# An order of steps of its own for the first block of a decoder trunk, and another PSUM bank for its inverse-root row

## The edit

The first block gets tables of its own (`FIRST_BEHIND`, `FIRST_ACT`, `FIRST_DVE`, `FIRST_POOL`), which now also hold its weight splits (`whole`, `part`), the row sums (`row`) and the bias rows. Its `inv` job, for the second block, moves on TensorE from behind the fourth piece of z7 to behind the fourth of z5, no longer waits for `q`, and writes PSUM bank G0 instead of the side bank. On VectorE all eight input scalings come ahead of `q`, `alpha`, `kp` and the shift `zs6`; `beta` comes behind `zs6`. On GpSimd `kappa` comes last. The tables of the other blocks, the tail, `MIX` and `FIN_HEAD` are set anew as well: in the later blocks `inv` moves from behind the first piece of z5 to behind its fifth, and the guess from z4's third to z5's third. No arithmetic is added or removed.

```diff
-BEHIND = [((2, 4), "lora0"), ((3, 5), "lora1"), ((4, 4), "lora2"), ((5, 0), "lora3"), ((5, 0), "inv"), ((6, 1), "norm")]
-PRE_STEPS = [step for i in range(len(PRE_F)) for r in range(PIECES) for step in [(f"z{i}", r)] + [(job, 0) for at, job in BEHIND if at == (i, r)]] + [("end", 0)]
+BEHIND = [((2, 4), "lora0"), ((3, 5), "lora1"), ((4, 4), "lora2"), ((5, 4), "lora3"), ((5, 4), "inv"), ((6, 1), "norm")]
+FIRST_BEHIND = [((2, 0), "bias"), ((3, 0), "lora0"), ((4, 1), "lora1"), ((4, 4), "lora2"), ((5, 1), "lora3"), ((5, 3), "inv"), ((7, 2), "norm")]
+with_jobs = lambda jobs: ([step for i in range(len(PRE_F)) for r in range(PIECES) for step in [(f"z{i}", r)] + [(job, 0) for at, job in jobs if at == (i, r)]]
+                          + [("end", 0)])
+PRE_STEPS, FIRST_STEPS = with_jobs(BEHIND), with_jobs(FIRST_BEHIND)
...
-BLOCK_ACT = [((0, 4), "mu0"), ((1, 2), "tanh"), ((1, 3), "lz_hi"), ((2, 5), "mu1"), ((3, 1), "sw0"), ((3, 1), "av0"), ((3, 4), "kk_sq0"),
-             ((3, 4), "mu2"), ((3, 4), "sw1"), ((3, 4), "av1"), ((3, 4), "kk_sq1"), ((3, 4), "mu3"), ((4, 3), "sw2"), ((4, 5), "av2"),
-             ((4, 5), "kk_sq2"), ((4, 5), "mu4"), ((5, 0), "sw3"), ((5, 0), "av3"), ((5, 1), "kk_sq3"), ((5, 5), "mu5"), ((6, 0), "ends"),
-             ((6, 0), "p_exc"), ((6, 0), "p_inv"), ((6, 0), "ak"), ((6, 3), "high0"), ((6, 5), "ascale"), ((7, 2), "high1"), ((7, 3), "mu6"),
-             ((8, 2), "high2"), ((8, 6), "high3"), ((8, 6), "mu7"), ((8, 6), "sum0"), ((8, 6), "sum1"), ((8, 6), "mu8")]
-BLOCK_DVE = [((0, 5), "zs0"), ((2, 1), "lz_lo"), ((2, 1), "zs1"), ((3, 1), "zs2"), ((4, 0), "zs3"), ((4, 2), "guess"), ((4, 4), "zs4"),
-             ((5, 1), "cum"), ((5, 4), "zs5"), ((6, 0), "q"), ((6, 0), "alpha"), ((6, 0), "scale0"), ((6, 0), "scale1"), ((6, 2), "kp"),
-             ((7, 0), "scale2"), ((7, 1), "scale3"), ((7, 1), "beta"), ((8, 2), "scale4"), ((8, 2), "zs6"), ((8, 2), "scale5"), ((8, 2), "scale6"),
-             ((8, 2), "scale7"), ((8, 2), "zs7"), ((8, 4), "zs8"), ((8, 4), "edge")]
-BLOCK_POOL = [((5, 2), "mean"), ((6, 1), "rinv"), ((8, 5), "low0"), ((8, 5), "low1"), ((8, 5), "low2"), ((8, 5), "kappa"), ((8, 5), "low3")]
-place = lambda at: len(PRE_STEPS) - 1 if at == (8, 6) else PRE_STEPS.index((f"z{at[0]}", at[1]))
-here = lambda table, s: [step for at, step in table if place(at) == s]
+XT_AT = [(7, 2), (7, 5), (8, 3), (8, 6)]
+
+
+PRE_PE, FIRST_PE = ([job for job, r in steps if r == (PIECES - 1 if job[0] == "z" else 0) and job not in ("inv", "bias", "end")] for steps in (PRE_STEPS, FIRST_STEPS))
+BLOCK_ACT = [((1, 0), "mu0"), ((1, 4), "tanh"), ((2, 1), "lz_hi"), ((2, 2), "mu1"), ((2, 4), "sw0"), ((2, 4), "av0"), ((3, 4), "kk_sq0"),
+             ((3, 4), "mu2"), ((4, 1), "sw1"), ((4, 5), "av1"), ((4, 5), "kk_sq1"), ((4, 5), "mu3"), ((4, 5), "sw2"), ((4, 5), "av2"),
+             ((4, 5), "kk_sq2"), ((5, 0), "mu4"), ((5, 2), "sw3"), ((5, 3), "av3"), ((5, 3), "kk_sq3"), ((5, 4), "mu5"), ((6, 0), "ends"),
+             ((6, 0), "p_exc"), ((6, 1), "p_inv"), ((6, 4), "ak"), ((6, 4), "high0"), ((7, 0), "ascale"), ((7, 3), "high1"), ((7, 5), "mu6"),
+             ((7, 5), "high2"), ((8, 2), "high3"), ((8, 4), "mu7"), ((8, 4), "sum0"), ((8, 4), "sum1"), ((8, 4), "mu8")]
+BLOCK_DVE = [((1, 0), "zs0"), ((1, 4), "lz_lo"), ((2, 3), "zs1"), ((3, 4), "zs2"), ((4, 3), "zs3"), ((5, 2), "guess"), ((5, 2), "zs4"),
+             ((5, 4), "cum"), ((5, 4), "zs5"), ((6, 1), "q"), ((6, 2), "alpha"), ((6, 2), "scale0"), ((6, 2), "scale1"), ((6, 3), "kp"),
+             ((6, 5), "scale2"), ((6, 5), "scale3"), ((6, 5), "beta"), ((7, 4), "scale4"), ((7, 5), "zs6"), ((8, 0), "scale5"), ((8, 0), "scale6"),
+             ((8, 0), "scale7"), ((8, 2), "zs7"), ((8, 6), "zs8"), ((8, 6), "edge")]
+BLOCK_POOL = [((6, 2), "mean"), ((6, 2), "rinv"), ((8, 1), "low0"), ((8, 5), "low1"), ((8, 5), "low2"), ((8, 5), "kappa"), ((8, 5), "low3")]
+FIRST_ACT = [((1, 4), "whole2"), ((1, 4), "mu0"), ((1, 5), "tanh"), ((6, 0), "whole3"), ((6, 0), "lz_hi"), ((6, 4), "mu1"), ((8, 0), "whole4"),
+             ((8, 2), "row2"), ((8, 6), "mu2"), ((8, 6), "bias"), ((8, 6), "sw0"), ((8, 6), "av0"), ((8, 6), "whole5"), ((8, 6), "kk_sq0"),
+             ((8, 6), "row3"), ((8, 6), "sw1"), ((8, 6), "av1"), ((8, 6), "kk_sq1"), ((8, 6), "mu3"), ((8, 6), "whole6"), ((8, 6), "sw2"),
+             ((8, 6), "av2"), ((8, 6), "kk_sq2"), ((8, 6), "mu4"), ((8, 6), "whole7"), ((8, 6), "sw3"), ((8, 6), "av3"), ((8, 6), "kk_sq3"),
+             ((8, 6), "mu5"), ((8, 6), "whole8"), ((8, 6), "ends"), ((8, 6), "p_exc"), ((8, 6), "high0"), ((8, 6), "p_inv"), ((8, 6), "high1"),
+             ((8, 6), "high2"), ((8, 6), "high3"), ((8, 6), "mu6"), ((8, 6), "ak"), ((8, 6), "ascale"), ((8, 6), "mu7"), ((8, 6), "sum0"),
+             ((8, 6), "mu8"), ((8, 6), "sum1")]
+FIRST_DVE = [((4, 2), "zs0"), ((4, 5), "part2"), ((6, 3), "lz_lo"), ((8, 0), "part3"), ((8, 0), "zs1"), ((8, 0), "part4"), ((8, 0), "zs2"),
+             ((8, 0), "part5"), ((8, 0), "zs3"), ((8, 0), "guess"), ((8, 2), "part6"), ((8, 2), "zs4"), ((8, 2), "part7"), ((8, 6), "cum"),
+             ((8, 6), "zs5"), ((8, 6), "scale0"), ((8, 6), "scale1"), ((8, 6), "scale2"), ((8, 6), "scale3"), ((8, 6), "scale4"), ((8, 6), "scale5"),
+             ((8, 6), "scale6"), ((8, 6), "scale7"), ((8, 6), "q"), ((8, 6), "alpha"), ((8, 6), "kp"), ((8, 6), "zs6"), ((8, 6), "beta"),
+             ((8, 6), "zs7"), ((8, 6), "zs8"), ((8, 6), "edge")]
+FIRST_POOL = [((2, 5), "mean"), ((5, 2), "rinv"), ((6, 0), "part8"), ((6, 4), "low0"), ((8, 1), "low1"), ((8, 2), "low2"), ((8, 5), "low3"),
+              ((8, 5), "kappa")]
+place = lambda at, b: len(steps_in(b)) - 1 if at == (8, 6) else steps_in(b).index((f"z{at[0]}", at[1]))
+ON_ACT, ON_DVE, ON_POOL = (FIRST_ACT, BLOCK_ACT), (FIRST_DVE, BLOCK_DVE), (FIRST_POOL, BLOCK_POOL)
+here = lambda tables, b, s: [step for at, step in tables[min(b, 1)] if place(at, b) == s]
...
+        inv_place = lambda b: ps[:, G0, 0:PB] if b == 1 else SIDE[1]
...
-                    mm = T.transpose(SIDE[1][:, j * P:(j + 1) * P], stat[:, 1, n:n + 1].broadcast_to([P, P]), ident)
+                    mm = T.transpose(inv_place(b)[:, j * P:(j + 1) * P], stat[:, 1, n:n + 1].broadcast_to([P, P]), ident)
...
-                for job, r in PRE_STEPS:
-                    if b == 0 and (job, r) == ("z2", 0):
+                for job, r in steps_in(b):
+                    if job == "bias":
                         bias_rows()
...
-                    if (job, r) == (("inv", 0) if b else ("z7", 3)) and b + 1 < ALL_BLOCKS:
-                        pe.wait_ge(*(pre_act.done(b, "av3") if b else pre_dve.done(b, "q")))
+                    if job == "inv" and b + 1 < ALL_BLOCKS:
+                        if b:
+                            pe.wait_ge(*pre_act.done(b, "av3"))
                         inv_row(b + 1)
...
 
-                for s, (job, r) in enumerate(PRE_STEPS):
+                for s, (job, r) in enumerate(steps_in(b)):
                     yield
-                    if b == 0 and (job, r) == ("z3", 0):
-                        bias_rows()
                     if b == 2 and (job, r) == ("z3", 0):
                         Prefix.own_loads(act)
-                    if b == 0 and job[0] == "z" and r == (3 if job == "z1" else 2) and 2 <= int(job[1:]) + 2 < len(PRE_F):
-                        high(int(job[1:]) + 2)
-                    if b == 0 and s in (place((2, 3)), place((3, 5))):
-                        norm_sum(2 if s == place((2, 3)) else 3)
-                    for step in here(BLOCK_ACT, s):
+                    for step in here(ON_ACT, b, s):
+                        if step == "bias":
+                            bias_rows()
+                        if step[:5] == "whole":
+                            high(int(step[5:]))
+                        if step[:3] == "row":
+                            norm_sum(int(step[3:]))
                         if step[:2] == "mu":
                             shift(int(step[2:]))
...
-                V.scalar_tensor_tensor(xt[:, k, :], xt[:, k, :], col("norm_mix_g")[:, k:k + 1], SIDE[1], ALU.mult, ALU.mult).then_inc(
+                V.scalar_tensor_tensor(xt[:, k, :], xt[:, k, :], col("norm_mix_g")[:, k:k + 1], inv_place(b), ALU.mult, ALU.mult).then_inc(
...
-TAIL = [(0.0000, "front0"), (0.0000, "evac0"), (0.0125, "score0"), (0.0208, "mask0"), (0.0667, "front1"), (0.0667, "evac1"), (0.0793, "score1"),
...
+TAIL = [(0.0084, "front0"), (0.0167, "evac0"), (0.0208, "score0"), (0.0208, "mask0"), (0.0708, "front1"), (0.0708, "evac1"), (0.0835, "score1"),
...
-FIN_HEAD = (0.8925, 0.8925, 0.9200, 0.9375, 0.9600, 0.9600, 0.9980, 0.9980)
+FIN_HEAD = (0.8900, 0.9025, 0.9200, 0.9475, 0.9675, 0.9700, 0.9980, 0.9980)
```

More of the change, by code:

```diff
@@ L113, with __init__ @@
 class Marks:
[L116 to L119, removed]
+    def __init__(self, sem, steps, first=None):
+        self.sem, self.rounds, self.seen = sem, (first or steps, steps), 0
+        assert sorted(set(self.rounds[0])) == sorted(steps)
     def mark(self, step):
```

(61 more changed lines are left out.)

## The program it belongs to

```python
def reference(x, p, norm_mix_g, w_in, ...):
    h = rms_norm(x, norm_mix_g[i])
    z = h @ w_cols
    zs = token_shift(z[..., :RWKV_COLS].astype(f32), mu_shift[i].astype(f32))
    ...
    w = -jax.nn.softplus(-(w0 + jnp.tanh(xw) @ w_up)) - 0.5
    a = jax.nn.sigmoid(a0 + xa @ a_up)
    kk = (k * k_k).reshape(B, S, H, N)
    kk = kk / jnp.maximum(jnp.linalg.norm(kk, axis=-1, keepdims=True), 1e-12)
    y = rwkv7_scan(rh, decay, kh, vh, kk, a)      # state update over all tokens
    ...
    swa_out = swa_sink_attention(zq, zk, zvv, sinks[i], rel_bias)
    x = x + jnp.concatenate([rwkv_out, swa_out], axis=-1) @ w_out[i]
    u = rms_norm(x, norm_mlp_g[i])
    x = x + jnp.square(jax.nn.relu(u @ w_ff_up[i])) @ w_ff_down[i]
    e = rms_norm(p[i] @ ple_proj[i], ple_norm_g[i])
    x = x + e * jax.nn.sigmoid(x @ ple_gate[i])
    return rms_norm(x, final_norm_g)
```

## Where the time went without the edit

| what | value |
|---|---|
| median of three runs | 820.86 us |
| profiled execution, its own time | 814.83 us |
| span of its slowest core, of all cores | 813.0 us, 804.3 to 813.0 us |
| TensorE matmul busy | 750.9 us (92%) |
| VectorE busy | 500.0 us (61%) |
| ScalarE busy | 428.2 us (53%) |
| GpSimd busy | 121.5 us (15%) |
| chain that ended last | PE 84%, ACT 5%, DVE 5%, issue 4% |

### Profiler output for the unedited kernel

One profiled execution on the slowest core, in us unless ns is written; L12 is line 12 of the kernel. 1 busy time (PEld: TensorE's weight loads), 2 busy tenths in 40 slices (PEclk: granted clock), 3 DMA queues, 4 the chain that ended last, 5 costly groups with the idle time before them and its releaser, 6 DMA issues.

```text
span 813.0 us, 33507 instructions; the slowest of 8 cores (804.3 to 813.0 us)
## 1 busy us (share of the span) xinstructions
PE 750.9 (92%) x15396; PEld 678.8 (83%) x15396; DVE 500.0 (61%) x829; ACT 428.2 (53%) x809; POOL 121.5 (15%) x217
## 2 busy tenths in 40 slices
PE   2969899999998999999989999989989999999995
PEld 2868889889888888988879898978788998989874
DVE  5575566566565565656757745846766565656565
ACT  4873474563652663843735822434665454535475
POOL 1171140140150150241130100140000000000000
PEclk9989999999998999999999999998999999999998
DMA  8831020030030030020012214052436565565742
GB/s 212 217 91 36 3 94 18 4 106 4 4 106 4 4 106 5 29 81 5 4 54 82 81 54 121 9 166 77 157 124 200 173 201 183 171 213 153 247 154 78
DMA packets 49561, 77.82 MB, mean 96 GB/s; under 512 B 4331, under 2 KB 35980, under 8 KB 49420
## 3 DMA queue, kind: packets, MB, share of 16 engines
q1 hardware_dynamic: 47376, 74.84, 30.3%
q10 hardware_dynamic: 2044, 0.84, 0.5%
HBM read 74.41 MB, written 1.64 MB: 94 GB/s over the span
## 4 chain that ended last, share of the span: by engine, by line
PE 84%; ACT 5%; DVE 5%; issue 4%; DMA 1%; SPq 0%; ACTq 0%; DVEq 0%
PE pre_ps L496 10%; PE pre_ps L498 8%; PE pre_ps L497 8%; PE pre_ps L575 6%; PE pre_ps L1674 5%; PE pre_ps L1677 5%; PE pre_ps L1678 5%; PE pre_ps L1711 4%; PE pre_ps L1714 4%; PE pre_ps L1715 4%; PE pre_ps L634 2%; PE pre_ps L548 2%; PE pre_ps L1531 2%; PE pre_ps L515 2%; PE pre_ps L561 2%
## 5 line engine op out<-in xcount | busy, mean ns | idle before, releaser
L496 PE MATMUL pre_ps<-pre_h_hi,pre_w_hi 128*128 128x256 f32 x576 | 179.8, 312 | 11.5 <-DVE pre_vz L954 6.3
L498 PE MATMUL pre_ps<-pre_h_hi,pre_w_lo 128*128 128x256 f32 x576 | 166.1, 288 | 4.0 <-issue 4.0
L497 PE MATMUL pre_ps<-pre_h_lo,pre_w_hi 128*128 128x256 f32 x576 | 166.4, 289 | 0.3 <-issue 0.3
L496 PEld LDWEIGHTS pre_ps<-pre_h_hi,pre_w_hi 128*128 128x128 f32 x576 | 112.9, 196 | 22.1 <-DVE pre_vz L954 6.6
L498 PEld LDWEIGHTS pre_ps<-pre_h_hi,pre_w_lo 128*128 128x128 f32 x576 | 113.3, 197 | 2.2 <-issue 2.2
L497 PEld LDWEIGHTS pre_ps<-pre_h_lo,pre_w_hi 128*128 128x128 f32 x576 | 113.4, 197 | 1.1 <-issue 1.1
L2019 DVE TENSOR_TENSOR w_first<-raw,w_first 128x1024 fp32r<-128x1024 f32 x55 | 67.0, 1220 | 29.0 <-ACT w_first L1804 28.9
L1804 ACT ACTIVATE w_first<-raw 128x1024 fp32r<-128x1024 f32 x55 | 57.9, 1054 | 39.8 <-PE pre_ps L1674 36.7
L575 PE MATMUL pre_ps<-pre_xs,pre_ax 32*32 32x32 f32 x5120 | 55.0, 195 | 8.4 <-issue 8.0
L575 PEld LDWEIGHTS pre_ps<-pre_xs,pre_ax 32*32 32x32 f32 x5120 | 49.2, 105 | 15.9 <-issue 9.9
L1126 POOL TENSOR_TENSOR pre_h_lo<-pre_xt,pre_h_hi 128x256 fp32r<-128x256 f32 x56 | 45.6, 835 | 100.2 <-ACT pre_h_hi L698 100.2
(11 more groups left out here) (308 smaller groups left out, 1808.4 us busy)
## 6 DMA issues: line engine op xcount, KB each, us to landing
raw<-in_w_ff_up SPq DMA_DIRECT2D x32, 512.0 KB, 4.1
raw<-in_w_ff_down SPq DMA_DIRECT2D x32, 512.0 KB, 4.6
pre_xt<-in_x_t SPq DMA_DIRECT2D x32, 256.0 KB, 3.5
pre_xt<-in_w_in SPq DMA_DIRECT2D x11, 512.0 KB, 4.4
raw<-in_w_out SPq DMA_DIRECT2D x8, 512.0 KB, 4.6
raw<-in_w_gate SPq DMA_DIRECT2D x8, 512.0 KB, 3.6
pre_kkr<-in_x SPq DMA_DIRECT2D x6, 512.0 KB, 3.5
pre_cum<-in_x SPq DMA_DIRECT2D x6, 512.0 KB, 3.8
```

What stands on the lines that cost most here:

```text
L496: T.matmul(dst, wh, hi[:, k, :], start=(k == 0), stop=False)
L497: T.matmul(dst, wh, lo[:, k, :], start=False, stop=False)
L498: mm = T.matmul(dst, wl, hi[:, k, :], start=False, stop=(k == DK - 1))
```

## Expected

TensorE was taken to set the time, busy nearly throughout. Gains of 3 us (z8 earlier), 1.5 us (clock) and 1 us (GpSimd's low halves) summed to 5.5 us, giving 815.4 us, range 810.5 to 820.5.

## Measured

Change in run time: +0.59%.

The changed kernel is slower: a median of 824.6 us over 20 runs against 818.79 us over 20 runs of the kernel before, a ratio of 1.0059 with a 95% interval of 1.0037 to 1.0080. That is 4.8 us. (Medians are over all runs, ratios over the undisturbed ones.)

A forecast was written before the change was run, and what follows sets the result against it.

The forecast's parts named there:

- part of the hole moves forward, z8 starts 3 us earlier: End of first block: TensorE's 6.3 us wait for zs6 partly becomes about 2 us at the row; z8 starts 3 us earlier.
- The rival reading, VectorE's order: First block, raised in the follow-ups: all eight scalings ahead of q, alpha and kp delay zs6; no chance given.
- The clock: In the 10 us behind the wait for zs6, clock 0.83 loses some 1.7 us; a shorter or split hole may return 1.5.
- GpSimd's low halves ahead of kappa: Start of the second block: GpSimd's low halves, now done before kappa, give perhaps 1 us.
- The later tables at zero: Later blocks: TensorE hardly waits there, so their new tables can give little; put at zero.
- The way to a loss that was named: Six later blocks: guess only shortly ahead of the row; 1.5 us wait at each takes 9 us, about 824 us.

## Review

### Why the prediction was wrong

**The result in one sentence.** The kernel was forecast to be 5.5 us faster and became 4.8 us slower (ratio 1.0059, 1.0037 to 1.0080), and the loss is made in the first block: with its tables alone the kernel took 1.0068 of the time before, with everything else alone 1.0012.

**The cause.** A block computes nine projections in order, z0 to z8. In the first block TensorE now reaches the row of inverse roots, placed in the projection z5, before GpSimd's Newton chain, which computes the roots, is done, and waits 3.9 us there on every core. As it works in order, the end of z5, z6, z7 and the norm sums wait too: the norm sums, which also moved from z6 to z7, start at 53.9 us instead of 43.8. VectorE has the scalings of the next block's input done at 52.3 us and must then wait for those sums, so that its steps `q`, alpha, kz and zs6 come late, and the projection z8, which needs zs6, starts at 59.1 us instead of 56.0. The first scores of the recurrence, where the first block ends, come at 68.1 us instead of 63.4, about the whole loss. With one sum of squares on ScalarE and the guess on VectorE moved forward, so that the chain starts some 7 us sooner, the wait was gone, z8 started at 53.3 us and the scores came at 62.2 us. With all later tables as before the change, that move took the kernel from 1.0068 of the time before to 0.9988 (0.9964 to 1.0012). With the new later tables it went from 1.0059 to 1.0036, and those intervals overlap.

**The step that failed: "part of the hole moves forward, z8 starts 3 us earlier".** The prediction had seen the wait at the row, as about 2 us, and took it for a piece of the old hole that only moves. It measured 3.9 us. The step was wrong in two places. First, the wait was longer: TensorE came to the row at 42.4 us, some 0.8 us sooner than a wait of 2 us for roots at 45.2 us implies, and the chain ended 1.2 us later than before (46.3 instead of 45.1 us). The mean that the chain starts from was ready sooner than before (36.3 against 37.7 us in the traces of the slowest cores), but the guess, its first step, stands behind the shift zs3 on VectorE, and zs3 now waited for ScalarE's part of that shift. Before, VectorE did zs3 and then stood until GpSimd had the mean:

```profile
36.34 0.48 DVE L954 SCALAR_TENSOR_TENSOR pre_kz<-pre_ps,pre_omu,pre_shifted 128x256 f32<-128x256 f32 x1 [0.27 <-ACT pre_shifted L740]
37.73 0.17 DVE L891 TENSOR_SCALAR pre_stat<-pre_stat 128x2 int32<-128x2 int32 x1 [0.91 <-POOL pre_stat L1132]
```

In the changed kernel the guess follows zs3 at once, and zs3 is late by 2.49 us of waiting, on every core:

```profile
37.90 0.48 DVE L976 SCALAR_TENSOR_TENSOR pre_kz<-pre_ps,pre_omu,pre_shifted 128x256 f32<-128x256 f32 x1 [2.49 <-ACT pre_shifted L762]
38.30 0.16 DVE L913 TENSOR_SCALAR pre_stat<-pre_stat 128x2 int32<-128x2 int32 x1
```

Second, the prediction followed VectorE from the row through its scalings to zs6 without asking when TensorE would hand it the norm sums, which the new table puts behind the row and in z7. With the norm sums alone put back into z6, and the wait of 3.9 us still there, z8 started at 56.1 us, 2.9 us earlier than in the changed kernel and level with the kernel before. So it was the place of the norm sums behind the wait that turned the moved hole into a longer one.

**The rival reading, VectorE's order.** All eight scalings stand ahead of `q` now. That order is harmless when the row is early (z8 at 53.3 us) and harmful when it is late: with the row alone put back into z7, VectorE stood 4.0 us in front of the scalings, z8 started at 57.4 us, and the kernel stayed at 1.0055. Neither placement is wrong by itself; row, roots, norm sums and scalings must fit together.

**The clock: wrong sign.** A shorter or split hole was to give back 1.5 us. The split hole came with more time at the lower clock. The clock, near 1.2 GHz in one stretch before (0.55 between 52 and 58 us), is now low in two, 0.58 from 46 to 52 us behind the wait at the row and 0.50 from 58 to 64 us behind the wait for zs6. Over the eight cores that is 13.7 us at the lower level instead of 6.8 (medians), and TensorE was busy in 10.4 us of them instead of 5.0; half of the difference, 2.7 us, is the estimated cost. No run changed the clock alone, and it is not the only way to a loss: with the row alone put back into z7, TensorE was busy at the lower clock for 4.5 us, no more than before the change, and the kernel still took 1.0055. The Trainium skill ("TensorE: Matmul & The Clock Gate", section "What's actually happening") has the low clock as the default state, which activity releases; the trace agrees, as the clock fell beside each of the two holes and rose behind steady work.

**GpSimd's low halves ahead of kappa: nothing gained.** They were to give 1 us. In the changed kernel they end at 61.0 us instead of 62.4, but the first scores come 4.7 us later all the same.

**The later tables at zero: unsure, and not the main cause.** Alone they took 1.0012 of the time before (0.9976 to 1.0048), which is no difference that was measured. Beside the repaired first block they took the kernel from 0.9988 to 1.0036. Of that the traces show 1.4 us of longer waits of TensorE at the scores, and a stretch from the seventh block to the eighth that took 61.6 to 63.0 us in five kernels with the new later tables, 60.3 to 61.3 in three with the old. What makes that stretch longer is open.

**The way to a loss that was named.** It was a wait at the row in six later blocks, for about 824 us. The median came out at 824.6 us, near that by luck: in the trace of the changed kernel the row waits for roots once, in the first block.

### What to carry to other kernels

When a job that waits is moved forward on an engine that works in order, first read off when its input is ready and when the engine will get there: here 46.3 and 42.4 us. Then list what else now stands behind it, and follow each of those results to the engine that needs it; here the norm sums, not the row, closed the chain. The cure in the first block was not to move the job back but to make its input sooner, by moving two short steps on the engines that feed it. And a step that needs nothing more can still be late because of the one ahead of it: the guess came late behind a shift that waited for another engine.

### What the runs showed of the hardware

Two short holes went with more time at the lower clock than one long one: with waits of 3.9 and 2.4 to 2.9 us and a busy stretch between them, six of the eight cores had TensorE near 1.2 GHz for 13.6 to 13.7 us, one for 10.2 and one for 6.8. Before the change, with one wait of 6.3 to 6.4 us, it was 6.8 us in seven cores and 10.2 in one.

The Newton chain on GpSimd is twelve operations on 128x2 elements, of 0.19 to 0.20 us each when left alone, but some took 1.0 to 1.2 us. In the changed kernel four did, three of them in a row, each beside a long operation of VectorE (a weight split, then two scans). VectorE, then GpSimd:

```profile
41.67 1.23 DVE L908 TENSOR_TENSOR pre_w_lo<-pre_raw,pre_w_hi 128x1024 fp32r<-128x1024 f32 x1 [0.46 <-ACT pre_w_hi L705]
42.81 2.37 DVE L996 TENSOR_TENSOR_SCAN pre_cum<-pre_between,pre_sw 128x520 f32<-128x520 bf16 x2
```

```profile
41.85 1.10 POOL L1162 TENSOR_TENSOR pre_stat<-pre_stat 128x2 f32<-128x2 f32 x1
43.02 1.01 POOL L1164 TENSOR_TENSOR pre_stat<-pre_stat 128x2 f32<-128x2 f32 x1
44.12 1.04 POOL L1166 TENSOR_SCALAR pre_stat<-pre_stat 128x2 f32<-128x2 f32 x1
```

With the chain started sooner it took 4.2 us (33.02 to 37.25) instead of 6.7 (38.74 to 45.45), with one such operation instead of four. That is 2.5 us, two thirds of the wait at the row. The Trainium skill ("SBUF — State Buffer", section "SBUF: two separate sides") says that a VectorE operation with two SBUF inputs and a GpSimd operation that reads SBUF lock each other out of a shared pair of ports for a whole instruction; the trace agrees: the three end at 42.95, 44.03 and 45.16 us, the split at 42.90 and the second scan at 45.18.
